# A two-layer hybrid decoder trunk on one core: VectorE's waits moved to where their data is read

## The chip, the cores and the metric

One core of a Trainium2 chip runs the whole program. The metric is the device time of one execution in microseconds (us); less is better.

## The reference

A decoder trunk of two layers over 256 tokens of width 1024, all float32. Each layer normalises its input, projects it once, and gives the columns to four mixers of width 256: MLA attention, NSA attention (compressed, selected and window branch), a gated linear recurrence (RG-LRU) and a Mamba-2 state-space mixer (SSD). Each mixer's output is normalised, and one output projection adds them to the residual. Then a SwiGLU feed-forward follows, dense in layer 0, top 2 of 8 experts in layer 1.

```python
for l in range(DEPTH):
    h = rms_norm(h_res, norm_mix[l])
    u = h @ w_in[l]
    y_a = mla_mixer(u[..., :o1], cos_m, sin_m, ...)
    y_b = nsa_mixer(u[..., o1:o2], cos_n, sin_n, ...)
    y_c = rglru_mixer(u[..., o2:o3], lru_conv_w[l], lru_conv_b[l], ...)
    y_d = ssd_mixer(u[..., o3:], ssd_conv_w[l], ssd_conv_b[l], ...)
    y = jnp.concatenate([rms_norm(y_a, g[0]), rms_norm(y_b, g[1]), rms_norm(y_c, g[2]), y_d], axis=-1)
    h_res = h_res + y @ w_out[l]
    h = rms_norm(h_res, norm_ffn[l])
    f = swiglu(h, ...) if l % 2 == 0 else moe_ffn(h, ...)
    h_res = h_res + f
```

Both causal convolutions are depthwise with four taps: `y[t] = b + sum_k w[k] * x[t + k - 3]`. The rotations (rope) turn pairs of columns, `x1*c - x2*s` and `x2*c + x1*s`. Each attention branch is a softmax whose output is divided by the row's sum.

## The kernel before

The order of each engine's work is written out by hand: one program each for TensorE, ScalarE, VectorE, GpSimd and SyncE, held together by semaphores. Tokens lie in two blocks of 128 (`tb`).

**Weights.** SyncE loads all large weights, 1 MB at a time, into a ring of 7 slots and waits before each load until VectorE is through with the slot. Float32 products are made of three products of rounded parts: ScalarE copies a slot to `w_hi` (L1290, L1317), VectorE writes the rest to `w_lo` (L1726, L1749), and TensorE multiplies hi by hi, hi by lo and lo by hi (L440 to L442). Activations are split the same way (`hT_hi`, `hT_lo`; VectorE's part is L1705). The unit in which the engines hand this on is the slot (`split`).

**The mixer of a layer.** TensorE makes the projections (L571, L574 and L440 to L442 with `hT`), transposes and up-projections; VectorE rotates queries and keys (`rope`), convolves (`conv`), and evicts. Then a loop over `n` in 0 to 9 takes the eight attention tiles `AJ`: MLA, selected, window and compressed, two token blocks each. In step `n` TensorE makes the scores of tile `n` (L684), then the product of probabilities and values of tile `n-2` (`products`, L724), then turns the probabilities of tile `n-1` (L699). VectorE adds the mask and takes the row extreme (`score_rows`, L1975), ScalarE takes the exponentials (`exps`, L1446) and evicts the turned probabilities (L1457), and VectorE scales the product by the reciprocal of the row's sum (`outputs`, L1990 to L1998; for win and cmp it is added to `ob` in L2001). `score_rows(n)` overwrites the buffer of tile `n-2` and so waits until ScalarE has evicted its turned probabilities.

**Other work in that loop.** VectorE: at `n` = 0 step sizes and the argument of the gelu (L2069 to L2077); at 1 the decay argument of the recurrence (L2082); at 2 the compressed keys' eviction (L2057) and the convolution of channel groups 4 and 5 (L1912 first tap, L1915 the other three), for which ScalarE's Silu (L1490) waits; at 3 keys (L2089) and four chained instructions of the recurrence (L2095 to L2100); at 4 the copy of x (L2032), `xdt` (L2034), the negated sums `nacs` (L2038) and the decay arguments (L2045, L2048), for which ScalarE's Exp waits (L1497, L1498); at 5 decays times C.B (L2110), which TensorE's `ssd_products` (L797, L800) reads; at 6 the skip and more of the recurrence; at 7 to 9 normalised outputs and the scans (L2156), with TensorE's sum of squares (L808) in between. TensorE also makes the decay sums (L776 to L778) and C.B (L787). The output projection has four units: unit 0 starts at 137 us in layer 0, unit 2 at 153 us behind the recurrent group's normalisation (L2161 to L2167, ScalarE L1526).

**Banks.** TensorE writes four PSUM banks in turn for VectorE and four for ScalarE. `bank(0)` waits until VectorE's count `dve_took` says that the bank of four before is free.

**How VectorE's instructions are held apart.** [...] `link(ins)` counts the instruction on a semaphore and waits for that count at once: the next instruction starts only when this one is done. `signal` does this with a semaphore that another engine also waits for, and `take_bank` with the count of emptied banks. Nearly every VectorE instruction of the mixer has one of the three, whether the next one reads its result or not:

```python
def link(ins):
    chain[0] += 1
    ins.then_inc(dve_chain, 1)
    dve.wait_ge(dve_chain, chain[0])
```

Where an instruction already has a semaphore and another engine has to be told too, a copy of one column into `flag` tells it: seven times in each layer's mixer (L1902, L2007, L2054, L2058, L2090, L2114, L2162) and after each token block in `add_sums` (L1739), which adds the projection to the residual (L1738). TensorE's transposes of the sums (L400, L892) wait for `half_added`, ScalarE's squares (L1275) for the flag.

## Time and profile before

| | |
|---|---|
| median of 3 runs | 1543.26 us (1540.25 to 1544.19) |
| profiled execution | span 1539.3 us; no time of its own beside the span |
| instructions | 20186 |
| TensorE busy | 1499.1 us, 97% |
| VectorE busy | 1241.3 us, 81%, 1292 instructions |
| ScalarE busy | 1008.8 us, 66% |
| mean DMA rate | 289 GB/s |

The page's curve over 40 slices shows four parts: the mixer of layer 0 (to about 164 us), the dense feed-forward, the mixer of layer 1 (about 411 to 553 us) and the experts. In the mixers' second halves DMA is nearly silent and the granted TensorE clock dips; in the experts DMA, TensorE and VectorE are all above 90%. "Busy" counts an instruction from its start to its acknowledged end, so two that overlap can follow each other faster than their durations say.

### The profile page before, as it was taken

The numbers are of one execution on the slowest core, as the hardware profiler recorded it, in microseconds if no ns is written. First come the engines' busy times: TensorE is split into PE (matmuls) and PEld (weight loads), VectorE is DVE, ScalarE is ACT, GpSimd is POOL, SyncE is SP. The second block draws the span as 40 slices with busy tenths as digits, with TensorE's granted clock in tenths as the row PEclk, the third lists the DMA queues.
The fourth block names the chain that finished last, engine by engine and source line by source line (L and its number), as shares of the span: only waits on it lengthen the run. The fifth ranks groups of instructions, "written<-read, shape, count | busy, mean of one in ns | idle before, by whom it ended". The sixth has DMA issues, their size and how long they took to land.

```text
span 1539.3 us, 20186 instructions
## 1 busy us (share of the span) xinstructions
PE 1499.1 (97%) x7411; PEld 1255.5 (82%) x7411; DVE 1241.3 (81%) x1292; ACT 1008.8 (66%) x932; POOL 78.0 (5%) x115
## 2 busy tenths in 40 slices
PE   8999999999999999999999999999999999999996
PEld 6977788888798778878888888888888888888885
DVE  6787644445568879999898888898899889889986
ACT  6475534444446657777777777777777777778764
POOL 3101000000000010000000000000000000000000
PEclk9997999999999999999999999999999999999999
DMA  9702755555440149999999999999999999999991
GB/s 323 234 1 75 232 187 179 190 192 190 164 165 1 56 162 386 393 363 381 395 388 350 396 394 346 394 396 347 393 396 345 395 396 342 396 397 345 394 396 73
DMA packets 189820, 444.23 MB, mean 289 GB/s; under 512 B 9697, under 2 KB 15982, under 8 KB 189758
## 3 DMA queue, kind: packets, MB, share of 16 engines
q1 hardware_dynamic: 185206, 427.81, 75.7%
q0 software_dynamic: 4528, 15.58, 3.8%
q8 instruction: 39, 0.64, 0.2%
q14 instruction: 23, 0.19, 0.0%
q10 hardware_dynamic: 24, 0.01, 0.0%
HBM read 435.51 MB, written 7.86 MB: 288 GB/s over the span
## 4 chain that ended last, share of the span: by engine, by line
PE 91%; DVE 5%; ACT 2%; issue 1%; DMA 0%; SPq 0%; POOL 0%; POOLq 0%; DVEq 0%; ACTq 0%
PE bank L441 27%; PE bank L442 26%; PE bank L440 26%; PE bank L571 2%; PE bank L497 2%; PE bank L574 1%; PE bank L724 1%; DVE work L1975 1%; ACT work L1446 0%; DVE w_lo L1726 0%; PE bank L942 0%; PE bank L665 0%; DVE work L1915 0%; PE bank L797 0%; PE bank L602 0%
## 5 line engine op out<-in xcount | busy, mean ns | idle before, releaser
L1749 DVE TENSOR_TENSOR w_lo<-ring,w_hi 128x2048 fp32r<-128x2048 f32 x372 | 846.5, 2290 | 176.8 <-ACT w_hi L1317 175.9
L1317 ACT ACTIVATE w_hi<-ring 128x2048 fp32r<-128x2048 f32 x372 | 711.8, 1916 | 223.6 <-PE bank L440 223.6
L441 PE MATMUL bank<-w_hi,xT_hi 128*128 128x512 f32 x896 | 353.5, 395 | 0.5 <-DVE xT_lo L2335 0.5
L442 PE MATMUL bank<-w_hi,xT_lo 128*128 128x512 f32 x896 | 349.5, 390 | 0.0
L440 PE MATMUL bank<-w_lo,xT_hi 128*128 128x512 f32 x896 | 239.9, 389 | 0.0
L441 PE MATMUL bank<-w_hi,hidT_hi 128*128 128x512 f32 x560 | 220.8, 394 | 2.8 <-DVE hidT_lo L1756 2.8
L442 PE MATMUL bank<-w_hi,hidT_lo 128*128 128x512 f32 x560 | 218.4, 390 | 0.0
L440 PEld LDWEIGHTS bank<-w_lo,xT_hi 128*128 128x128 f32 x896 | 168.2, 188 | 35.5
L441 PEld LDWEIGHTS bank<-w_hi,xT_hi 128*128 128x128 f32 x896 | 168.2, 188 | 34.5 <-DVE xT_lo L2335 0.7
L442 PEld LDWEIGHTS bank<-w_hi,xT_lo 128*128 128x128 f32 x896 | 168.4, 188 | 33.8
L441 PE MATMUL bank<-w_hi,hT_hi 128*128 128x512 f32 (+2 forms) x384 | 148.7, 390 | 5.5 <-DVE hT_lo L1705 2.7
L440 PE MATMUL bank<-w_lo,hidT_hi 128*128 128x512 f32 x560 | 149.4, 389 | 0.0
L442 PE MATMUL bank<-w_hi,hT_lo 128*128 128x512 f32 (+2 forms) x384 | 147.1, 386 | 0.0
L441 PEld LDWEIGHTS bank<-w_hi,hidT_hi 128*128 128x128 f32 x560 | 105.2, 188 | 24.6 <-DVE hidT_lo L1756 3.4
L440 PEld LDWEIGHTS bank<-w_lo,hidT_hi 128*128 128x128 f32 x560 | 105.1, 188 | 22.3
L442 PEld LDWEIGHTS bank<-w_hi,hidT_lo 128*128 128x128 f32 x560 | 105.2, 188 | 21.3
L1323 ACT ACTIVATE hidT_hi<-bank 128x512 fp32r<-128x512 f32 x70 | 41.2, 599 | 101.7 <-PE bank L497 101.7
L1726 DVE TENSOR_TENSOR w_lo<-ring,w_hi 128x2048 fp32r<-128x2048 f32 (+1 forms) x34 | 77.3, 2283 | 25.0 <-ACT w_hi L1290 24.6
L440 PE MATMUL bank<-w_lo,hT_hi 128*128 128x512 f32 (+2 forms) x384 | 92.5, 380 | 0.0
L441 PEld LDWEIGHTS bank<-w_hi,hT_hi 128*128 128x128 f32 x384 | 73.7, 192 | 20.7 <-issue 4.6
L442 PEld LDWEIGHTS bank<-w_hi,hT_lo 128*128 128x128 f32 x384 | 73.7, 192 | 13.6
L1290 ACT ACTIVATE w_hi<-ring 128x2048 fp32r<-128x2048 f32 (+1 forms) x34 | 64.2, 1901 | 27.6 <-PE bank L440 16.4
(377 smaller groups left out, 1309.6 us busy)
## 6 DMA issues: line engine op xcount, KB each, us to landing
ring<-in_moe_w_gate_dram SPq DMA_DIRECT2D x112, 1024.0 KB, 9.5
ring<-in_moe_w_up_dram SPq DMA_DIRECT2D x112, 1024.0 KB, 9.4
ring<-in_moe_w_down_dram SPq DMA_DIRECT2D x112, 1024.0 KB, 9.1
ring<-in_ffn_w_gate_dram SPq DMA_DIRECT2D x14, 1024.0 KB, 5.1
ring<-in_ffn_w_up_dram SPq DMA_DIRECT2D x14, 1024.0 KB, 5.1
ring<-in_ffn_w_down_dram SPq DMA_DIRECT2D x14, 1024.0 KB, 4.9
ring<-in_w_in_dram SPq DMA_DIRECT2D x12, 1024.0 KB, 6.1
ring<-in_w_out_dram SPq DMA_DIRECT2D x8, 1024.0 KB, 7.7
```

The lines of the kernel that those rows point to most:

```text
L440: return pe.matmul(o, x_hi, w, start=False, stop=stop)
L441: pe.matmul(o, x_hi, w, start=start, stop=False)
L442: return pe.matmul(o, x_lo, w, start=False, stop=False)
L497: mm = pe.transpose(banks[2 + v][:, f * P:(f + 1) * P], hid[:, v, f * P:(f + 1) * P], ident[:, :])
L571: mm = pe.matmul(b[i][:, 0:S], wk, hT_hi[:, 4 * h + k, :], start=start and not low, stop=stop and low)
L574: pe.matmul(b[i][:, 0:S], wk, hT_lo[:, 4 * h + k, :], start=False, stop=False)
L724: mm = pe.matmul(b[:, h * HD:(h + 1) * HD], probT[0:rows, n % 2, i * P:(i + 1) * P], v, start=(kb == 0), stop=(kb == nb - 1))
L1290: act.activation(dst[:, :, 0:n], slot_k(p)[:, :, 0:n], ACT.Copy).then_inc(hi_ready, 1)
L1317: act.activation(w_hi[:, (base + at) % SPLIT, :], ring[:, i, :], ACT.Copy).then_inc(hi_ready, 1)
L1323: act.activation(hidT_hi[:, v, :], banks[2 + v][:, :], ACT.Copy).then_inc(hidT_hi_ready, 1)
L1726: dve.tensor_tensor(dst[:, :, 0:n], slot_k(p)[:, :, 0:n], hi[:, :, 0:n], ALU.subtract)\
L1749: dve.tensor_tensor(w_lo[:, v, :], ring[:, (base + at) % RING, :], w_hi[:, v, :].bitcast(F32), ALU.subtract).then_inc(lo_ready, 1)
```

## The change

`step(ins)` counts an instruction on `dve_chain` without waiting, `after(made)` waits for such a count, `tell` is `signal` without the wait, and `empty_bank` is `take_bank` without it. Waits then stand in front of the instruction that reads the data. Where another engine waited for a flag copy, it waits for the count of emptied banks that TensorE's program notes in `mark` (`latT`, `ckv`, `cmp`, `dec`, `cb`, `lsq`, `pv`), or for `half_added`. `conv` goes tap by tap over its channels, each tap waiting for the same channel's tap before. The four products of `rope` are unlinked. `weights_of` takes the reciprocal and the gate out of `outputs` and stands before `score_rows`. At `n` = 4 `xdt` moves behind the decay arguments; at `n` = 0 the product of the step sizes moves behind the gelu's first square. ScalarE's and TensorE's own instructions and their order stay as they are.

```diff
+            def step(ins):
+
+                chain[0] += 1
+                ins.then_inc(dve_chain, 1)
+                return chain[0]
+
+            def after(made):
+                dve.wait_ge(dve_chain, made)
...
+            def tell(ins, name, s):
+
+                counts[name] = counts.get(name, 0) + 1
+                ins.then_inc(s, 1)
...
+            def empty_bank(ins):
+
+                ins.then_inc(dve_took, 1)
...
+                after(chain[0])
                 for i, (a, t) in enumerate(((v[0], cos), (v[1], sin), (v[1], cos), (v[0], sin))):
-                    link(dve.tensor_tensor(r[i], a, t, ALU.mult))
-                link(dve.tensor_tensor(v[0], r[0], r[1], ALU.subtract))
+                    made = step(dve.tensor_tensor(r[i], a, t, ALU.mult))
+                after(made)
+                step(dve.tensor_tensor(v[0], r[0], r[1], ALU.subtract))
                 return dve.tensor_tensor(v[1], r[2], r[3], ALU.add)
...
-                        signal(dve.tensor_tensor(r, r, banks[4 + 2 * tb + half][:, :], ALU.add), "half", half_added)
-                    signal(dve.tensor_copy(flag[:, 0:1], ones[:, 0:1]), "res", res_ready)
+                        dve.tensor_tensor(r, r, banks[4 + 2 * tb + half][:, :], ALU.add).then_inc(half_added, 1)
...
+                dve.wait_ge(nsa_roped, counts["nsa_roped"])
                 v = utok[:, :, QR + KVR:QR + KVR + ROPE]
...
-                    for i in range(lo, hi):
-                        link(dve.tensor_scalar(dst[:, i, :], raw[:, i, 0:S], pcol(l, w, i), pcol(l, bias_, i),
-                                               ALU.mult, ALU.add))
-                        for t in range(1, 4):
...
+                    made = {}
+                    for t in range(4):
+                        for i in range(lo, hi):
+                            if t == 0:
+                                ins = dve.tensor_scalar(dst[:, i, :], raw[:, i, 0:S], pcol(l, w, i), pcol(l, bias_, i),
+                                                        ALU.mult, ALU.add)
+                            else:
+                                after(made[i])
...
+                            if (t, i) != (3, hi - 1):
+                                made[i] = step(ins)
                     return ins
...
+                dve.wait_ge(dve_took, took[0])
+                tell(conv(xb, lraw, "lcw", "lcb", 2, 0, 2), "lru_conv", lru_conv)
...
+                def weights_of(n):
+
+                    br, tb = AJ[n]
+                    dve.wait_ge(exp_ready, 8 * l + n + 1)
+                    weighed[n] = step(dve.reciprocal(coef[:, n, :], rsum[:, n, :]))
...
                 for n in range(len(AJ) + 2):
+                    if n >= 2:
+                        weights_of(n - 2)
                     if n < len(AJ):
                         score_rows(n)
                     if n == 4:
...
+                        for tb in range(TB):
+                            step(dve.tensor_tensor(xdt[:, tb, :].rearrange("p (h d) -> p h d", h=SSD_H),
...
                     if n == 2:
                         b = filled()
-                        take_bank(dve.tensor_copy(ckv[0:NC, :], b[0:NC, 0:2 * HD]))
-                        signal(dve.tensor_copy(flag[:, 0:1], ones[:, 0:1]), "cmp", cmp_ready)
-                        signal(conv(xbc, xraw, "scw", "scb", 6, 4, 6), "ssd_conv", ssd_conv)
+                        empty_bank(dve.tensor_copy(ckv[0:NC, :], b[0:NC, 0:2 * HD]))
+                        tell(conv(xbc, xraw, "scw", "scb", 6, 4, 6), "ssd_conv", ssd_conv)
```

On the other engines only waits are renamed, for example:

```diff
-                        act.wait_ge(ssd_vec, 4 * l + 3)
+                        act.wait_ge(dve_took, mark["dec", l])
...
-                        act.wait_ge(res_ready, 2 + tb + 1)
+                        act.wait_ge(half_added, 4 + 2 * tb + 2)
```

`take_bank` stays for `nacs` and for the win and cmp outputs; `link` stays where the next instruction reads the result (L2076, L2095 to L2098, L2153, the reciprocal before L2167). A wait on `dve_took` stands in front of the product with `zs`.

## Rows read from the trace of the kernel before

**Rows 1.** the page, busy time, share of the span and instructions of each engine

```profile
PE 1499.1 (97%) x7411; PEld 1255.5 (82%) x7411; DVE 1241.3 (81%) x1292; ACT 1008.8 (66%) x932; POOL 78.0 (5%) x115
```

**Rows 2.** busy time in stretches: length, then each engine's busy us (instructions), granted clock, DMA share, GB/s

```profile
600.00:1500.00 900.00, 898.82 (x4120) 744.55 (x4119) 808.36 (x547) 670.28 (x443) 31.83 (x16) 1.00 1.02 380
...
60.00:80.00 20.00, 20.00 (x138) 16.72 (x138) 18.55 (x43) 4.63 (x12) 0.00 (x0) 1.00 0.33 122
```

**Rows 3.** who waited for whom, TensorE, layer 0, 84 to 160 us: us, times, longest

```profile
PE bank L776 <- DVE work L1975: 1.8, 1, 1.8
PE bank L808 <- ACT hn L1516: 1.2, 1, 1.2
PE bank L441 <- ACT w_hi L1290: 1.1, 1, 1.1
PE bank L441 <- ACT work L1457: 0.8, 1, 0.8
PE bank L724 <- ACT work L1457: 0.6, 1, 0.6
PE bank L724 <- DVE work L2048: 0.2, 1, 0.2
```

**Rows 4.** the same view, layer 1, 477 to 560 us: the row that differs

```profile
PE bank L724 <- DVE work L2048: 0.3, 1, 0.3
```

**Rows 5.** VectorE in order of time (start, us, engine, line, operation, tiles); durations of two lines

```profile
9.31 0.88 DVE L1705 SCALAR_TENSOR_TENSOR hT_lo<-bank,par,hT_hi 128x256 fp32r<-128x256 f32 x2 [4.08 <-ACT hT_hi L1300]
...
9.31 1.40 DVE L1705 SCALAR_TENSOR_TENSOR hT_lo<-bank,par,hT_hi 128x256 fp32r<-128x256 f32 x3 [4.08 <-ACT hT_hi L1300]
...
L1705 DVE SCALAR_TENSOR_TENSOR hT_lo<-bank,par,hT_hi x24: 475/478/484, 9.3 to 410.1; 128x256 fp32r<-128x256 f32 x24
...
609.72 6.69 DVE L1749 TENSOR_TENSOR w_lo<-ring,w_hi 128x2048 fp32r<-128x2048 f32 x3
...
L1749 DVE TENSOR_TENSOR w_lo<-ring,w_hi 128x2048 fp32r<-128x2048 f32 x372 | 846.5, 2290 | 176.8 <-ACT w_hi L1317 175.9
```

**Rows 6.** timeline of VectorE and ScalarE, layer 0, 93 to 111 us; idle time and its releaser in brackets

```profile
93.39 0.15 DVE L2058 COPY flag<-ones 128x1 f32<-128x1 f32 x1
93.58 0.41 DVE L1912 TENSOR_SCALAR work<-work,par 128x256 f32<-128x256 f32 x1
...
95.79 1.28 ACT L1490 ACT_TABLE_LOAD   x1
97.60 1.49 ACT L1490 ACTIVATE work<-work 128x1536 f32<-128x1536 f32 x1 [0.53 <-DVE work L1915]
...
102.90 0.57 ACT L1457 ACTIVATE work<-bank 128x512 f32<-128x512 f32 x1
...
103.78 0.29 DVE L1975 CUSTOM_DVE_ANT_0 work<-bank,cbias 128x128 f32<-128x128 f32 x1
...
105.47 0.89 DVE L2034 TENSOR_TENSOR work<-work 128x256 f32<-128x256 f32 x2
...
110.40 1.06 ACT L1497 ACTIVATE work<-work 128x1024 f32<-128x1024 f32 x1 [0.63 <-DVE flag L2054]
```

**Rows 7.** timeline of VectorE and TensorE, layer 0, output projections

```profile
146.08 0.15 DVE L2162 COPY flag<-ones 128x1 f32<-128x1 f32 x1
...
153.01 0.47 PE L441 MATMUL bank<-w_hi,hT_hi 128*128 128x512 f32 x1 [1.07 <-ACT w_hi L1290]
```

**Rows 8.** timeline of VectorE and ScalarE, layer 1, sums behind the output projection

```profile
551.52 0.15 DVE L1739 COPY flag<-ones 128x1 f32<-128x1 f32 x1
...
551.71 1.06 ACT L1275 ACTIVATE hn<-xres 128x1024 f32<-128x1024 f32 x1 [6.36 <-DVE flag L1739]
```

**Rows 9.** busy time in stretches: first output projection; the same 92 matmuls of both layers

```profile
137.18:142.90 5.72, 5.71 (x24) 4.39 (x24) 5.58 (x7) 2.44 (x2) 0.00 (x0) 1.00 0.28 77
115.59:135.47 19.88, 19.88 (x92) 18.00 (x93) 11.50 (x44) 11.42 (x30) 0.94 (x2) 0.57 0.00 1
508.41:521.81 13.40, 13.40 (x92) 12.39 (x93) 11.37 (x43) 11.33 (x30) 0.94 (x2) 0.87 0.00 1
```

More of the change, by code:

```diff
@@ L671, in scores @@
                     if br == "cmp":
-                        pe.wait_ge(cmp_ready, 2 * l + 2)
+                        pe.wait_ge(dve_took, mark["cmp", l])
                     per = 4 if br == "cmp" else 512 // nk
@@ L706, in products @@
                     if br == "cmp":
[L707 removed]
+                        pe.wait_ge(dve_took, mark["ckv", l])
                     if n == 0:
@@ L2002, in outputs @@
                         if n == len(AJ) - 1:
-                            signal(ins, "o", o_ready)
+                            tell(ins, "o", o_ready)
                         else:
-                            link(ins)
-                    if n == 1:
-                        signal(dve.tensor_copy(flag[:, 0:1], ones[:, 0:1]), "o", o_ready)
+                            step(ins)
                 def turned_output(grp):
@@ L2031, in _ @@
                         b = filled()
[L2032 to L2036 removed]
+                        empty_bank(dve.tensor_copy(xtok[:, :, :], b[:, :].rearrange("p (t c) -> p t c", t=TB)))
                         b = filled()
@@ L2044, in _ @@
                                 h = 2 * hp + i
-                                link(dve.scalar_tensor_tensor(out=dec0[:, h, :], in0=b[:, i * S:(i + 1) * S],
-                                                              scalar=nacs[:, 0, h:h + 1], in1=dbound[:, :],
-                                                              op0=ALU.add, op1=ALU.min))
+                                dve.scalar_tensor_tensor(out=dec0[:, h, :], in0=b[:, i * S:(i + 1) * S],
+                                                         scalar=nacs[:, 0, h:h + 1], in1=dbound[:, :],
+                                                         op0=ALU.add, op1=ALU.min)
                                 ins = dve.scalar_tensor_tensor(out=dec1[:, h, :], in0=b[:, i * S + P:(i + 1) * S],
@@ L2127, in _ @@
                                                       op0=ALU.add, op1=ALU.mult))
                         dve.wait_ge(lru_act, 5 * l + 1)
-                        link(dve.scalar_tensor_tensor(out=lgate[:, :, :], in0=lgate[:, :, :], scalar=1.0, in1=g,
+                        step(dve.scalar_tensor_tensor(out=lgate[:, :, :], in0=lgate[:, :, :], scalar=1.0, in1=g,
                                                       op0=ALU.add, op1=ALU.mult))
+                        after(skipped)
                         for tb in range(TB):
@@ L2155, in _ @@
                         for i in range(2):
-                            link(dve.tensor_tensor_scan(la[:, i, :], lt2[:, i, :], lb[:, i, :], 0.0, ALU.mult, ALU.add))
-                        signal(dve.scalar_tensor_tensor(out=lgate[:, :, :], in0=lgate[:, :, :], scalar=0.5, in1=la[:, :, :],
+                            scanned = step(dve.tensor_tensor_scan(la[:, i, :], lt2[:, i, :], lb[:, i, :], 0.0, ALU.mult,
+                                                                  ALU.add))
+                        after(scanned)
+                        tell(dve.scalar_tensor_tensor(out=lgate[:, :, :], in0=lgate[:, :, :], scalar=0.5, in1=la[:, :, :],
                                                         op0=ALU.mult, op1=ALU.mult), "lru_vec", lru_vec)
@@ L2160, in _ @@
                         b = filled()
-                        take_bank(dve.tensor_scalar(lrstd[:, :], b[:, 0:S], EPS, None, ALU.add))
-                        signal(dve.tensor_copy(flag[:, 0:1], ones[:, 0:1]), "lru_vec", lru_vec)
+                        empty_bank(dve.tensor_scalar(lrstd[:, :], b[:, 0:S], EPS, None, ALU.add))
                     if n == 9:
```

211 lines of the change are left out of this document (93 added, 118 removed).

## The prediction

> **What bounds the kernel now.** I read the page first: TensorE is busy 97% of the span [rows 1]. Then the long stretch behind the second mixer: in 900 us TensorE is idle for 1.2 us [rows 2]. The change touches nothing there, so it keeps its length and only starts earlier or later. The projections at the head of a mixer are the same: between 60 and 80 us TensorE is never idle, while VectorE has some idle time of its own [rows 2]. What VectorE saves in front of 80 us is therefore worth nothing; its cover is TensorE's queue, and if that were gone the rotations and convolutions there would count (some 50 links, 6 us a layer by the price below). What remains is the attention, scan and state-space part of each mixer and its output projections, about 84 to 164 us in layer 0 and 477 to 553 us in layer 1. So I asked for TensorE's waits there: in layer 0 they add up to 5.7 us [rows 3]. Layer 1 repeats the rows except the one on the projection weights (none) and the last of them, 0.3 us [rows 4]: 4.7 us. **Only these gaps, the tail of layer 1 and the clock can give time back**: an upper bound of 10.4 us before the clock.
>
> **What one link costs.** A link makes the next VectorE instruction wait until the previous one has been acknowledged. The kernel has both kinds side by side: of the hT_lo instructions (478 ns each), the two of a pair carry no wait and both are over after 0.88 us, so the second starts 0.40 us after the first; the third stands behind a wait and all are over after 1.40 us, so it starts 0.52 us after the second [rows 5]. [...] Does a wait that is already satisfied cost anything? The three w_lo instructions wait on ScalarE's semaphore each; they take 6.69 us together, with 2.29 us for the last that leaves 2.20 us from start to start [rows 5], so a satisfied wait leaves the overlap in place. I take 0; the bound above is a link's 0.12 us.
>
> [...]
>
> **Part by part, layer 0; layer 1 has the same rows 392.9 us later.**
> 1. *Scores 0 and 1, the small block between.* Four links go from VectorE's queue in front of the exponentials of scores 1, and one bank link: 5 x 0.12 = 0.6 us. ScalarE and the scores 2 follow, 0.6 us earlier. The reciprocal of output 0 moves into VectorE's idle time there: another 0.2 us.
> 2. *Scores 2, convolution 4 to 6.* One bank link, one link on the copy, the flag copy (0.19 us from its start to the next one's [rows 6]) and seven links inside the convolution go. Tap by tap over two channels, each tap waits for the instruction before last, which ended by then, so the waits are satisfied. 0.12 + 0.12 + 0.19 + 7 x 0.12 = 1.3 us; with part 1, VectorE ends the convolution 1.9 us earlier. But ScalarE then is late: its table load in front of the Silu runs until 97.07 us, 0.53 us before the convolution ends [rows 6], and moves up only with part 1's 0.6 us. **Silu starts 1.1 us earlier, not 1.9**, and so does all behind it on ScalarE.
> 3. *Scores 4.* VectorE starts them at 103.78 us; ScalarE's eviction that they wait for ends at 103.47 us [rows 6]. VectorE's own chain gets 2.5 us shorter, ScalarE's 1.1 us plus what it waits less for scores 3. So scores 4 start about 1.35 us earlier, held by ScalarE. TensorE stands 1.8 us for their bank [rows 3]: 0.45 us of it stays.
> 4. *Decays.* xdt moves behind the decay block (two instructions in 0.89 us [rows 6]), seven links go (0.84 us), the flag copy too (0.19 us; ScalarE waits for it [rows 6]). The decays are ready 1.35 + 0.9 + 0.8 + 0.2 = 3.3 us earlier. ScalarE can't take them so soon: it still has two evictions and the squares. It does the Exp about 2 us earlier, and exponentials 5 about 2.9 us. That closes TensorE's gaps of 0.2 and 0.6 us [rows 3]. From here on TensorE is the bound, without a gap, until 135 us; the weights of each output now stand before the scores (0.3 us), under TensorE's work. Their wait for the exponentials holds nothing up: the scores behind it wait for an eviction that ScalarE does after these.
>  Parts 1 to 4: 1.35 + 0.2 + 0.6 = **2.2 us**; layer 1, with 0.3 for 0.2, **2.3 us**. Bounds: 0.8 us (the two small gaps alone, the first held by ScalarE) and 2.6 us (all three).
> 5. *Output projections, layer 0.* VectorE's chain leads from outputs 6 over the scan, the rstd of the recurrent group and its reciprocal to TensorE's 1.07 us gap before 153.01 us [rows 7]. Links that go: outputs 6, turned output 3, between the two scans, the gate after them, lrstd, output 7, the pair into yT: 7 x 0.12 = 0.84 us, and the flag copy [rows 7], 0.19 us: **1.0 us**. Bounds 0.2 (copy alone) and 1.1 us (the gap). Kept waits (reciprocal, nacs, win and cmp banks) save nothing. TensorE then runs without a gap to 164 us.
> 6. *Output projections, layer 1.* No such gap, since TensorE ran at 1.2 GHz there; only the wait for the squares counts, 3 x 0.12 = **0.4 us** (bounds 0 and 1.2).
> 7. *Sums of layer 1.* ScalarE waits for the flag copy that follows two sums [rows 8]; now it waits for the second sum. One link and the copy: **0.3 us** (bounds 0.1 and 0.5). In layer 0 the same place is under ScalarE's weight splits and TensorE: 0.
> 8. Added waits (nsa_roped behind the split of p+9, dve_took before the first convolution and before the zs product) take the place of links at once before the same readers: 0. No DMA moves to another queue; SyncE's loads wait for w_lo and move up with it.
>
> Sum: 2.2 + 1.0 + 2.3 + 0.4 + 0.3 = **6.2 us**. The profiled execution has no time of its own but its span, 1539.3 us, which would become 1533.1 us; the median of the runs is 4.0 us above the span, and 1543.3 - 6.2 = **1537.1 us** (-0.4%). The kernel's three runs lie 3.9 us apart, so 0.3% (4.6 us) is about what can be told from no change, and this forecast lies only just beyond.
>
> **Rivals.**
> - *ScalarE and TensorE's order hold the first part* (0.18). The gap before scores 4 hardly shrinks, because VectorE, ScalarE and TensorE take turns without slack. For it: 0.31 us of slack on ScalarE [rows 6]. Against: ScalarE itself waits 0.53 us for the convolution. Gain 0.8 x 2 + 1.0 + 0.7 = 3.3 us: 1540.0 us.
> - *Links are free* (0.10), the change does not do what it says: what is left is flag copies, xdt and the reciprocals out of the way. Scores 4 start 0.4 us earlier, the two small gaps close: 1.2 us a layer, plus copies of 0.2 us at two places: 2.8 us, 1540.5 us. Against it rows 5.
> - *TensorE keeps its clock* (0.14). The same 92 matmuls take 19.88 us in layer 0 at a mean granted clock of 0.57 and 13.40 us in layer 1 at 0.87 [rows 9]: in layer 0 the clock fell to 1.2 GHz near 117 us, after the gaps before scores 4 and exponentials 5, and rose near 133 us. With the gaps mostly gone it may not fall or rise as early as in layer 1: 6.5 us more, 1530.6 us. For it: the gaps are the ones that the change closes; against: small matmuls keep the array little used with or without gaps.
> - *Slower: the clock falls for longer* (0.08). Starting earlier, layer 1 gets layer 0's long stretch, 6.5 us, and in both layers it holds through the first output projection: 5.7 us at 2.4 GHz [rows 9], twice that at 1.2 GHz, less the rest of the gap behind it (1.2 us for L808 [rows 3], 0.7 us counted): 5.0 us each. 6.5 + 10 - 6.2 = 10.3 us more than before: 1553.6 us. It decides once more than 6.2 us is lost to the clock; 12 us of work at 1.2 GHz do that.
> - The forecast has 0.50.
>
> **How the numbers follow.** Forecast and clock rival are faster by over 0.3%, except about a tenth of the forecast, where the gain is 3.5 to 4.6 us; part of the first rival reaches 4.6 us as well. Faster 0.61, within 0.3% 0.31, slower 0.08. The bounds of the parts add to 2.1 and 8.1 us, so the forecast's own range is 1535 to 1541 us. The range for 8 in 10 takes in both small rivals at the top with the runs' scatter, 1542, and the clock rival at the bottom, 1530.
>
> **What would show it.** Right: the seven flag copies a layer are gone; convolution 4 to 6 takes 3.1 us from first start to last end instead of 4.0; second of two unlinked 256-column instructions 0.40 us after the first; TensorE's wait for scores 4 falls from 1.8 to about 0.5 us and the gaps of 0.2 and 0.6 us vanish; the gap before the third output projection in layer 0 shrinks to some 0.4 us; the expert stretch keeps its length. Wrong: spacing unchanged (links free), the 1.8 us gap still there (rival 1), or a granted clock in the two stretches of rows 9 that is far from 0.57 and 0.87, which would move the time by more than all links.

## The result, and the profile after

| | before | after |
|---|---|---|
| median of 5 executions each, us | 1543.26 (1540.25 to 1548.48) | 1530.54 (1528.52 to 1531.07) |
| profiled execution, span, us | 1539.3 | 1529.4 (time 1530.98) |
| VectorE busy, instructions | 1241.3, 1292 | 1217.5, 1272 |

The ratio is 0.9914, 95% interval 0.9892 to 0.9936: 12.7 us less, where 6.2 were forecast. The page of after, in answer to [rows 1], then the stretches of [rows 2]:

```profile
PE 1493.3 (98%) x7411; PEld 1250.6 (82%) x7411; DVE 1217.5 (80%) x1272; ACT 1008.5 (66%) x932; POOL 77.9 (5%) x115
```

```profile
600.00:1500.00 900.00, 898.82 (x4122) 744.51 (x4121) 806.73 (x540) 670.29 (x443) 31.86 (x16) 1.00 1.01 377
60.00:80.00 20.00, 20.00 (x140) 16.72 (x139) 14.32 (x37) 4.83 (x11) 0.00 (x0) 1.00 0.35 129
```

The expert stretch is the same to the hundredth. At the head of the mixer TensorE is as full as before. So the time has to come from the places that the prediction looked at. TensorE's waits there, in answer to [rows 3], layer 0, 84 to 160 us:

```profile
PE bank L724 <- ACT work L1461: 1.7, 1, 1.7
PE bank L440 <- DVE hT_lo L1727: 1.3, 1, 1.3
PE bank L777 <- DVE work L1993: 0.8, 1, 0.8
PE bank L440 <- ACT w_hi L1294: 0.5, 1, 0.5
PE bank L440 <- ACT work L1461: 0.3, 1, 0.3
```

The wait for scores 4 fell from 1.8 to 0.8 us. The waits of 0.2 and 0.6 us are gone, and the one on the projection weights is half of what it was. But a wait of 1.7 us in front of products 6 is new in this view. (The wait of 1.3 us on hT_lo lies behind the mixer; before had it too, 1.37 us at 167.95 us, outside this window.) Without it the waits add up to 3.3 us against 5.7, so 2.4 us less, while the layer became more than nine shorter. The timeline says where. First TensorE at the head of the attention in each trace, before and then after:

```profile
82.93 1.16 PE L684 MATMUL bank<-work 96*128 96x128 f32 x8 [0.86 <-ACT work L1436]
```

```profile
81.68 1.16 PE L684 MATMUL bank<-work 96*128 96x128 f32 x8 [0.87 <-ACT work L1440]
```

After is 1.25 us ahead here, ahead of any edit that was given a price. This offset can't be put down to the change: in the experiments below the same matmul starts at 83.2 and 83.0 us in two variants of after (e3, e14), and at 81.8 us in two variants of before that leave the head as it is (e10, e13). The rows of after that answer to [rows 6], [rows 7] and [rows 8]: the last convolution, table load and Silu, scores 4, the Exp of the decays, the third output projection, and the sums of layer 1:

```profile
91.74 0.72 DVE L1931 TENSOR_SCALAR work<-work,par 128x256 f32<-128x256 f32 x2
92.38 2.44 DVE L1935 SCALAR_TENSOR_TENSOR work<-work,par 128x256 f32<-128x256 f32 x6
...
94.11 1.28 ACT L1494 ACT_TABLE_LOAD   x1
95.41 1.48 ACT L1494 ACTIVATE work<-work 128x1536 f32<-128x1536 f32 x1
...
101.31 0.29 DVE L1993 CUSTOM_DVE_ANT_0 work<-bank,cbias 128x128 f32<-128x128 f32 x1 [0.35 <-ACT work L1461]
...
107.21 1.04 ACT L1501 ACTIVATE work<-work 128x1024 f32<-128x1024 f32 x1
...
142.28 0.47 PE L440 MATMUL bank<-w_hi,hT_hi 128*128 128x512 f32 x1 [0.52 <-ACT w_hi L1294]
...
537.28 2.47 DVE L1762 TENSOR_TENSOR xres<-xres,bank 128x512 f32<-128x512 f32 x4
...
538.59 1.06 ACT L1279 ACTIVATE hn<-xres 128x1024 f32<-128x1024 f32 x1 [5.97 <-DVE xres L1762]
```

Less the offset, scores 4 start 1.2 us earlier (103.78 to 101.31) and the third output projection 9.5 us earlier (153.01 to 142.28). In between lie the matmuls of [rows 9]. They begin with products 4, for which TensorE waits 0.62 us in before; in after they run from there to the same matmul, layer 0 and layer 1. First the row of before:

```profile
115.59 1.08 PE L724 MATMUL bank<-work 128*128 128x64 f32 x8 [0.62 <-ACT work L1457]
```

```profile
112.15:125.73 13.58, 11.88 (x93) 10.82 (x93) 10.15 (x44) 11.20 (x30) 0.94 (x2) 1.00 0.01 1
495.56:509.83 14.27, 12.57 (x94) 11.36 (x94) 10.33 (x44) 11.20 (x30) 0.94 (x2) 0.95 0.00 1
```

**Layer 0's stretch took 19.88 us at a granted clock of 0.57 and now takes 13.58 us at 1.00: 6.3 us of the 9.9 us by which the two profiled spans differ.** Layer 1's had been at 0.87 and is 0.9 us longer, with a wait of 1.7 us in it. The trace's record of the clock puts one long stretch of before at a granted clock of 0.50, and nothing of that length anywhere in after. The record is a share of full speed, and no run shows a frequency: the 2.4 and 1.2 GHz of the prediction stand for 1.00 and 0.50. At 0.50 the 128x512 matmuls of before start 0.43 us apart (L441 and L442, 533.12 to 535.68 us, 1.2 columns a ns), at 1.00 0.23 us apart (539.73 to 541.32 us). The first row is before, right up to the fall, the second the stretch itself:

```profile
110.00:116.64 6.64, 5.80 (x47) 5.50 (x47) 6.12 (x28) 4.13 (x11) 0.81 (x2) 1.00 0.01 2
116.64:133.71 17.07, 17.07 (x73) 15.62 (x72) 10.54 (x36) 11.42 (x30) 0.94 (x2) 0.50 0.00 0
```

After has short stretches at half clock (0.50) instead:

```profile
126.01:129.42 3.41, 3.08 (x10) 2.33 (x9) 3.38 (x5) 2.20 (x3) 0.00 (x0) 0.50 0.01 2
508.30:515.13 6.83, 6.83 (x24) 5.44 (x23) 5.23 (x7) 3.07 (x4) 0.00 (x0) 0.50 0.00 0
```

A word on names, since the recorded texts below differ from the kernel here. The wait of 0.62 us stands in front of products 4 and the wait of 0.2 us in front of products 3, by the kernel's own `n`: a group of eight records in L724 has one block of keys (`n` 2 or 4), one of sixteen has two (`n` 3 or 5). The recorded expectations say products 5 and products 4 for the two. "The wait for scores 4" is TensorE's in front of the second pair of decay sums, whose bank VectorE frees with scores 4.

So two questions stood: is the clock's part an effect of the change or the luck of one profile, and if an effect, of which edit?

### The profile page after: what moved, and what is told of

Its sections match the earlier page's. It is cut to its first block, busy times and chain, and to the rows that moved or that the text cites. A ratio compares the mean times of both kernels' runs of the same rounds, so it can differ in the third digit from the quotient of the medians.

```text
span 1529.4 us, 20064 instructions
## 1 busy us (share of the span) xinstructions
PE 1493.3 (98%) x7411; PEld 1250.6 (82%) x7411; DVE 1217.5 (80%) x1272; ACT 1008.5 (66%) x932; POOL 77.9 (5%) x115
## 4 chain that ended last, share of the span: by engine, by line
PE 92%; ACT 4%; DVE 3%; issue 1%; DMA 0%; SPq 0%; POOL 0%; POOLq 0%; DVEq 0%; ACTq 0%
PE bank L440 27%; PE bank L441 27%; PE bank L439 26%; PE bank L570 3%; PE bank L496 2%; PE bank L573 1%; PE bank L724 1%; PE bank L684 1%; ACT work L1450 1%; ACT w_hi L1294 0%; PE bank L734 0%; ACT work L1461 0%; PE bank L946 0%; PE bank L699 0%; PE bank L602 0%
## 5 line engine op out<-in xcount | busy, mean ns | idle before, releaser
L441 PE MATMUL bank<-w_hi,xT_lo 128*128 128x512 f32 x896 | 349.5, 390 | 0.0
L441 PE MATMUL bank<-w_hi,hidT_lo 128*128 128x512 f32 x560 | 218.4, 390 | 0.0
L441 PEld LDWEIGHTS bank<-w_hi,xT_lo 128*128 128x128 f32 x896 | 168.4, 188 | 33.8
L441 PE MATMUL bank<-w_hi,hT_lo 128*128 128x512 f32 (+2 forms) x384 | 147.2, 387 | 0.0
L441 PEld LDWEIGHTS bank<-w_hi,hidT_lo 128*128 128x128 f32 x560 | 105.2, 188 | 21.3
L441 PEld LDWEIGHTS bank<-w_hi,hT_lo 128*128 128x128 f32 x384 | 74.0, 193 | 13.7
```

The costliest lines, as they stand in the source:

```text
L441: return pe.matmul(o, x_lo, w, start=False, stop=False)
```

## The experiments

Fifteen runs were made in four sets; three of them (e5, e6, e12) are the two kernels once more. The kernel before ran beside every set, 88 times, and once more as e5. These 89 executions fall into three groups: 33 from 1535.3 to 1539.2 us (median 1537.3), 50 from 1540.1 to 1544.4 (median 1542.5), 6 from 1547.0 to 1549.0 (median 1548.4). The profiles fit this: the execution of 1537.3 us has no stretch of 17 us at half clock, those of about 1540 to 1543 us have one. An execution without a profile is judged by its time alone. **One such stretch costs 5.2 us**, and before has at least one in 56 of 89 executions. The kernel after was run 12 times: 1528.5 to 1531.1 us, median 1530.1.

The mark above which an execution counts as one with the stretch is 1539.6 us for the kernels made from before, 1537 for e2, and 1534 for after and the others made from it: 5.2 us on top of 1530 are only 1535. "Without" is the median of the executions below the mark.

| kernel | waits of TensorE, us: scores 4 / products 4 | above the mark | clock 0.990 or less | median | without |
|---|---|---|---|---|---|
| before | 1.8 / 0.62 | 56 of 89 | 57 | 1542.2 | 1537.3 |
| e1, both filled | 0.6 / none | 0 of 12 | 1 | 1537.6 | 1537.6 |
| e9, first filled | 0.6 / 0.62 | 4 of 12 | 4 | 1537.2 | 1536.5 |
| e10, later filled | 1.8 / none | 0 of 12 | 1 | 1535.7 | 1535.7 |
| e13, one flag less | 1.8 / 0.43 | 0 of 12 | 0 | 1536.1 | 1536.1 |
| e7, all flags less | 1.5 / 0.43 | 0 of 10 | 1 | 1535.0 | 1535.0 |
| e8, taps only | 1.3 / 0.62 | 5 of 12 | 6 | 1536.6 | 1535.7 |
| e15, early edits only | 1.8 / 0.62 | 5 of 12 | 5 | 1537.8 | 1537.2 |
| after | 0.8 / none | 0 of 12 | 0 | 1530.1 | 1530.1 |
| e2, after with links | 1.5 / none | 0 of 6 | 0 | 1533.2 | 1533.2 |
| e3, scores 4 late | 1.7 / none | 1 of 6 | 0 | 1530.8 | 1530.6 |
| e11, decays late | 0.8 / 0.37 | 0 of 6 | 0 | 1530.3 | 1530.3 |
| e14, decays later | 0.8 / 0.64 | 3 of 9 | 3 | 1532.3 | 1531.3 |
| e4, after filled | none / none | 0 of 6 | 0 | 1528.3 | 1528.3 |

The column of the clock counts the executions whose mean granted clock is 0.990 or less; in before they are the same ones, but for three. It is a second sign, since the mark is a mild one for a kernel that is somewhat quicker. The five executions of before in the result all lie in the upper two groups, which is why the ratio of that comparison is at the large end.

### Filling TensorE's waits in the kernel before (e1)

```diff
 products(n):
+    if n == 4: keep_busy(b, 1)
 ssd_sums(), before the first matmul:
+    if hp == 0: keep_busy(b, 3)
```

> The kernel before, with four dummy matmuls a layer for TensorE alone: three groups of the filler that the kernel has elsewhere stand in front of the first matmul of the sums, and one in front of products 4, where TensorE waits 1.8 us and 0.2 us. VectorE's and ScalarE's work is untouched and nothing is left out. Clock theory (the gaps of TensorE in the first layer let the clock fall for 17 us, and closing them gave half the gain): the granted clock between 115 and 135 us is above 0.8 where it was 0.57, and the kernel is 4 to 8 us faster, near 1537 us. Chance theory (the clock falls there or not whatever stands in the gaps): the clock of that stretch is as low as before, and the time is within 1 us of before or slower by the fillers' 1 to 2 us.

1537.58 us (1534.66 to 1539.45, 12), ratio to before 0.9974 (0.9958 to 0.9989). Not one execution is above 1539.6 (one, 1539.45 us, is at a clock of 0.990), where before has 11 of 17 in the same set. The granted clock between 115 and 135 us is 0.87 in the profile. VectorE's work was not touched. So TensorE's waits bring the stretch on, not something of VectorE's; the chance theory, in which the gaps don't matter, is out. The size was overrated, 3.0 us below before's median of the same set where 4 to 8 were expected: the fillers take away the long stretch and give back nothing else.

The filler under `n == 4` did not meet the wait of 0.2 us, which is still in the trace. It stands where the 0.62 us were (e1, TensorE):

```profile
110.32 2.00 PE L726 MATMUL bank<-work 128*128 128x64 f32 x16 [0.22 <-DVE work L2052]
...
115.00 0.70 PE L665 MATMUL bank<-cbias,ident 128*128 128x256 f32 x2
115.60 1.10 PE L726 MATMUL bank<-work 128*128 128x64 f32 x8
```

### Links back into the kernel after (e2)

```diff
 def step(ins):          +    dve.wait_ge(dve_chain, chain[0])
 def tell(ins, name, s): +    dve.wait_ge(s, counts[name])
 def empty_bank(ins):    +    dve.wait_ge(dve_took, took[0])
```

> The kernel after, in which every step, tell and emptied bank waits at once for its own instruction again, so nearly all of VectorE's links are back; the flag copies stay gone, the new order of xdt, the weights and the taps stays. Nothing is left out. Link theory (0.12 us a link, 2.2 us a layer, 1 us at the output projections): VectorE has the 0.52 us spacing again, TensorE waits about 1.5 us for the first sums, and the kernel is 4 to 5 us slower than after by the gaps, and up to 7 us more if the clock falls with them: 1535 to 1542 us. Links-are-free theory: within 1 us of after, 1530.5 us.

1533.16 us (1532.12 to 1535.32, 6): 3.1 us more than after, where 4 to 5 were expected. In the trace the last convolution has its spacing of before again (e2, VectorE):

```profile
92.24 0.86 DVE L1934 TENSOR_SCALAR work<-work,par 128x256 f32<-128x256 f32 x2
93.14 3.09 DVE L1938 SCALAR_TENSOR_TENSOR work<-work,par 128x256 f32<-128x256 f32 x6
```

From first start to last end 3.99 us, against 3.08 us in after. TensorE waits 1.5 us for scores 4 again. Links are not free; they are worth 3.1 us here. The rest of the gain stays in this kernel, the absence of the long stretch too.

### Scores 4 delayed in the kernel after (e3)

```diff
 score_rows(n), first:
+    if n == 4: 7 x link(dve.tensor_copy(flag[:, 0:1], ones[:, 0:1]))
```

> The kernel after with seven linked flag copies (0.19 us each, 1.3 us) in VectorE's queue in front of scores 4, once a layer. Nothing is left out. Clock theory: TensorE's wait for the first sums goes from 0.8 back to about 2.1 us, and with that gap the clock falls again for a long stretch in layer 0: 2.6 us by the gaps and 5 to 8 us by the clock, 1538 to 1541 us. Chance theory: only the gaps, at most 2.6 us, 1533 us, with the clock as in after.

1530.79 us (1528.74 to 1535.26, 6). TensorE's wait for scores 4 is 1.7 us, nearly what before had, and the profile has no half clock in layer 0 at all. The clock theory in its first form, that this large gap was the one, expected 1538 to 1541 us and finds no support here. But one execution of the six, 1535.26 us at a clock of 0.991, stands 4.1 us above the next and 4.7 above the median of the rest (0.995 to 0.997). That is about the size of one long stretch; it has no profile, so it is not shown that the large gap alone never brings one.

### What is left of the waits filled in the kernel after (e4)

```diff
 products(6):
-    keep_busy(b, 3)
+    keep_busy(b, 6)
 ssd_sums(), before the first matmul:
+    if hp == 0: keep_busy(b, 2)
```

> The kernel after with two groups of the filler in front of the first matmul of the sums (a wait of 0.8 us) and six instead of three in front of products 6 (a wait of 1.7 us), in both layers. TensorE alone has more to do; nothing is left out. Clock theory: what is left of half clock at 126 us and at 508 us (3.4 and 6.8 us long) vanishes, 2 to 5 us faster than after, 1526 to 1528 us. Chance theory: same as after within 1 us, the low stretches only sit elsewhere.

1528.29 us (1527.64 to 1530.98, 6), 1.8 us below after's median of 12, where 2 to 5 were expected. The stretch at 126 us is gone from the profile; two short ones of 3.4 us in layer 1 stay. Two of six executions have a mean granted clock of 0.998, which after never reached (0.991 to 0.996). It is the quickest kernel of the study, by little.

### Both kernels profiled again (e5, e6)

> The kernel before, profiled once more, unchanged, to see how its stretches at half clock differ from one execution to the next. If the gaps of TensorE set them (they are the same 1.8, 1.2, 1.1, 0.9, 0.8, 0.6 and 0.2 us in every execution), the long stretch of 17 us at 117 us is there again, within some 2 us. If it is chance, the stretches lie elsewhere and have other lengths, and their sum goes with the time: 1537 to 1548 us.

> The kernel after, profiled once more, unchanged. If the new order of the work sets the stretches at half clock, they are again one of 3.4 us near 126 us, one of 6.8 us near 508 us and one of 3.4 us near 549 us. If it is chance, they lie elsewhere or are gone, and the time is between 1527 and 1532 us.

The kernel before took 1537.30 us in this execution. The same 1.8 us wait stands in front of 103 us, but this time the clock fell right behind it and came back at once (e5; the wait lies in the first row, the last two are the matmuls of [rows 9]):

```profile
98.00:106.17 8.17, 6.30 (x52) 5.68 (x52) 7.65 (x29) 6.86 (x19) 0.00 (x0) 1.00 0.01 2
106.17:109.58 3.41, 3.41 (x19) 3.38 (x18) 3.13 (x9) 0.72 (x3) 0.00 (x0) 0.50 0.00 0
116.36:130.64 14.28, 12.27 (x93) 10.86 (x93) 12.08 (x45) 11.31 (x30) 0.94 (x2) 0.98 0.01 2
503.58:517.02 13.44, 11.99 (x93) 10.76 (x93) 11.32 (x44) 11.31 (x30) 0.94 (x2) 1.00 0.01 1
```

So the forecast's 19.88 us for layer 0 was one of two outcomes of the same program. In the other it takes 14.28 us. Among them TensorE waits 1.4 us in front of products 6: that wait is not new in after; in the profile of before half clock had hidden it.

The same trace shows one way in which an execution escapes. The short fall made TensorE's matmuls behind 106 us longer (the eight of products 2 take 1.81 us, 1.00 in the first profile), and so products 4 came without their wait (e5, TensorE; 115.59 us and 0.62 us of wait in the first profile):

```profile
116.36 1.10 PE L724 MATMUL bank<-work 128*128 128x64 f32 x8
```

It is not the only one: layer 1 of this trace and both layers of e15 have the 0.62 us and no fall within 13 us behind it. After repeated itself: 1530.16 us, half clock near 125 and 511 us again (3.4 us each, where the first profile had 6.8 us at 508), no long stretch.

### Flags alone (e7), taps alone (e8)

```diff
 e7, the seven places and the copy in add_sums:
-    signal(dve.tensor_copy(flag[:, 0:1], ones[:, 0:1]), ...)
     and the reader waits for the semaphore of the instruction before
 e8: conv() as in the change, all else as before
```

> The kernel before with the seven flag copies a layer taken out and ScalarE and TensorE waiting for the semaphores of the instructions before them instead; every link and the order of VectorE's work stay. Nothing is left out. By the terms of the forecast: 0.3 us a layer in front of the first sums (0.19 us flag, less of it where ScalarE holds), the flag in front of the decays 0.2 us, 0.2 us at the output projections of the first layer and 0.2 us at the sums of the second: 1 to 1.5 us faster than before at an equal clock. Rival (the flags and the order carried most of the gain, since the kernel with its links back lost only 2.6 us of it): 3 us or more at an equal clock.

> The kernel before with the convolutions alone tap by tap, each waiting for the instruction that it reads and not for the one before it; all else keeps its links. Nothing is left out. Forecast: seven links (0.84 us) less in convolution 4 to 6, of which ScalarE's table load lets 0.53 us a layer through, and nothing from the convolutions before 80 us: 0.5 to 1.1 us faster than before at an equal clock. Rival (what is saved before 80 us counts too): some 20 links more, 2.4 us a layer, 3 us or more faster.

Flags alone: 1535.01 us (1532.75 to 1536.05, 10), ratio 0.9954 (0.9938 to 0.9971), none with a long stretch. Against the lower group of before it gains 2.3 us, between the two expectations. Taps alone: 1536.57 us, ratio 0.9979 (0.9956 to 1.0002): 5 of 12 executions from 1540.16 to 1547.81. Without them 1535.7 us, a gain of 1.6 us and not the 0.5 to 1.1 expected. Its profile has the long stretch in layer 1, right behind the same place, and the stretch has the same length (e8):

```profile
494.00:501.69 7.69, 6.80 (x54) 6.22 (x53) 7.03 (x33) 4.72 (x16) 0.96 (x2) 1.00 0.01 2
501.69:518.76 17.07, 17.07 (x70) 14.94 (x68) 9.79 (x30) 10.89 (x28) 0.94 (x2) 0.50 0.00 0
```

Flags against taps pointed at a later gap than the one for scores 4: the wait in front of products 4 is 0.43 us in e7 and 0.62 us in e8, and the falls of before and e8 come 1 to 2 us behind it.

### Which gap: one filled at a time (e9, e10)

```diff
 e9, ssd_sums(), before the first matmul:
+    if hp == 0: keep_busy(b, 3)
 e10, products(n):
+    if n in (4, 5): keep_busy(b, n - 3)
```

> The kernel before with three dummy matmuls of TensorE in front of the first matmul of the sums, in both layers, and no others: they fill 1.2 us of the wait of 1.8 us and leave the later ones. Nothing is left out. What the runs so far show: the kernel before comes at 1537, 1542 or 1547 us, by how many stretches of 17 us at half clock an execution has (none, one, two); the profiles with one show it fall 1 to 2 us behind the wait of 0.62 us in front of products 5. First-gap theory (the wait of 1.8 us lets the clock fall): no more than 1 execution in 10 is above 1539.5 us, and the median is near 1537 us. Later-gap theory (the wait of 0.62 us does): if that wait is still there, half of the executions or more lie at 1540 us and above.

> The kernel before with one dummy matmul in front of products 4 and two in front of products 5, in both layers: they fill the waits of 0.22 and 0.62 us and leave that of 1.8 us. Nothing is left out. Later-gap theory: no more than 1 execution in 10 is above 1539.5 us, and the median is near 1537 us. First-gap theory: as the kernel before, two thirds of the executions above 1539.5 us, median near 1542 us.

e9: 1537.22 us (1535.51 to 1547.57, 12), ratio 0.9990 (0.9970 to 1.0010); four executions with a long stretch, two of them by their times with both layers' (1547.3 and 1547.6). That is more than the first-gap theory allowed and less than the half that the later-gap theory expected. The filler had closed most of the large wait; the small one is there and the stretch follows it (e9, waits from 98 to 118 us, then the clock):

```profile
PE bank L724 <- ACT work L1459: 0.6, 1, 0.6
PE bank L778 <- DVE work L1977: 0.6, 1, 0.6
```

```profile
117.10:134.17 17.07, 17.07 (x73) 15.59 (x72) 10.41 (x34) 11.42 (x30) 0.94 (x2) 0.50 0.00 0
```

e10: 1535.72 us (1533.26 to 1538.87, 12), ratio 0.9967 (0.9953 to 0.9981), none above 1539.6 (one of 1538.53 us has a clock of 0.989 and may be one), with the wait of 1.8 us untouched, against 16 of 23 of before in the same set. Its one filler stands in front of products 4 and closes the 0.62 us; the two meant for the later products stand where TensorE did not wait, and the 0.2 us in front of products 3 stay as well:

```profile
PE bank L778 <- DVE work L1977: 1.8, 1, 1.8
PE bank L726 <- DVE work L2050: 0.2, 1, 0.2
```

**The small wait of 0.62 us in front of products 4 is what the long stretch needs; the large one in its full length is not.** With the small one, before, e8, e9 and e15 have the stretch in a third to six tenths of the executions. Without it, e10 and e1 have it in two of 24 at most, and e1 is e9 with one filler more, on just this wait. Two things stay open. Every kernel that had the stretch also has 0.5 us or more of the wait for scores 4, since no run closed that one wholly and left the small one. And e9's 4 of 12 against 16 of 23 of before in its set may be chance or may say that the large wait makes the stretch more frequent.

### One flag less, and the gap put back into the kernel after (e13, e11, e14)

```diff
 e13, before: the flag behind the decays goes
-    act.wait_ge(ssd_vec, 4 * l + 3)
+    act.wait_ge(dve_took, mark["dec", l])
 e11 (8 copies), e14 (11 copies), after: between the decays of the two pairs
+    if hp == 1: 8 or 11 x link(dve.tensor_copy(flag[:, 0:1], ones[:, 0:1]))
```

> The kernel before with one flag copy a layer less: the one behind the decays, where ScalarE now waits for the emptied bank itself. Every link, the other flags and the order stay; nothing is left out. Later-gap theory: ScalarE's exponentials of the decays and exponentials 5 come 0.2 us earlier, TensorE's wait in front of products 5 falls from 0.62 to 0.43 us as with all flags gone, and with it most of the executions above 1539.5 us go: at most 2 in 10 of them, median near 1537 us, while an execution without a long stretch gains 0.4 us at most. Rival (the wait must be closed wholly, or another flag did it): half or more of the executions still at 1540 us and above.

> The kernel after with eight linked flag copies (0.19 us each, 1.5 us) in VectorE's queue between the decays of the two pairs of heads, once a layer, so that ScalarE has the decays and with them exponentials 5 later, and TensorE waits in front of products 5 again. Nothing is left out. Later-gap theory: with a wait of 0.5 us or more there, executions above 1534 us come back (one long stretch at half clock costs 5 us), in half of them or more. First-gap theory: none of them, only the waits themselves, up to 2 us over the two layers: 1531 to 1533 us.

> The kernel after with eleven linked flag copies (2.1 us) instead of eight between the decays of the two pairs of heads, once a layer. With eight TensorE's wait in front of products 5 was 0.37 us; it should now be about 0.9 us. Nothing is left out. If a wait there is enough to bring the long stretch at half clock, a third or more of the executions are above 1534 us; if it takes the wait of 1.8 us ahead of it as well (which this kernel does not have), none are, and the median is 1531 to 1532 us.

e13: 1536.07 us (1533.92 to 1538.93, 12), ratio 0.9971 (0.9955 to 0.9988). One copy of one element less, twice in the kernel, and the wait is

```profile
PE bank L724 <- ACT work L1458: 0.4, 1, 0.4
```

and no execution has the long stretch, against 13 of 26 of before in the same set. That is 4.0 us at the median against this set and 6.1 us against all executions of before. Without a stretch it gains 1.2 us, where 0.4 was the bound. The offset of some 1.2 us at the head, which comes and goes among the variants of either kernel, is of that size, so this is not settled.

e11: 1530.25 us, a wait of 0.37 us and no stretch in six. e14: 1532.26 us (1530.52 to 1538.78, 9); three executions at 1535.98, 1536.24 and 1538.78, and the profile is one of them (e14: the waits, then before and in the fall):

```profile
PE bank L777 <- DVE work L1993: 0.8, 1, 0.8
PE bank L724 <- DVE work L2134: 0.6, 1, 0.6
```

```profile
109.00:116.24 7.24, 6.53 (x52) 6.24 (x53) 6.28 (x31) 5.13 (x18) 0.92 (x1) 1.00 0.01 2
116.24:133.31 17.07, 17.07 (x70) 14.94 (x69) 8.09 (x29) 10.42 (x24) 0.94 (x2) 0.50 0.00 0
```

So with a wait of 0.64 us at that place the stretch comes into the kernel after, links gone and flags gone, with 0.8 us in place of 1.8 us ahead of it. The 0.2 us in front of products 3 are back too in e14 and not in e11, but e7 and e13 have them without the stretch. With 0.37 and 0.43 us it never came, in 28 executions of e7, e11 and e13.

### More of after, and the early edits alone (e12, e15)

> The kernel after, unchanged, in more executions, beside the same executions of the kernel before. If the change took the long stretches at half clock away, none of ten or more executions is above 1533.5 us, and their median is 1530.5 us; if the seven so far were lucky, one or more lie at 1535 us. It also tells whether the filler in the kernel after, 1528.3 us, gains anything.

> The kernel before with the change's edits in front of 84 us alone (the rotations, the evictions of the projections, the latent norms, the first three convolutions, the compressed inputs), some 50 links a layer; all behind stays as before, flags included. Nothing is left out. Forecast: nothing, since TensorE's queue covers it: executions without a long stretch lie at 1537 us within 0.5 us as before, and two thirds have a long stretch (median 1542 us). Rival (the head of the mixer counts): 1535.5 us or less in the executions without a long stretch.

e12: 1529.98 us (1528.59 to 1530.69, 6), none above 1533.5: after has no lucky median, in 12 executions by now. e15: 1537.76 us (1535.68 to 1549.16, 12), ratio 1.0002 (0.9977 to 1.0028), five of twelve with a long stretch, 1537.2 us without. Some 50 links a layer in front of 84 us are worth nothing, as forecast.

## Why the prediction was right and where it failed

**What it got right.** The gaps for scores 4 and behind moved as forecast. Less the offset of 1.25 us: the convolution starts 0.6 us earlier (forecast 0.6) and takes 3.08 us (3.1); the Silu starts 0.9 us earlier (1.1) and stands directly behind its table load, held by ScalarE; scores 4 start 1.2 us earlier (1.35); the Exp of the decays 1.9 us (2). Of the 1.8 us wait 0.8 stay, not 0.45: scores 4 gain 0.13 us less than forecast, and TensorE arrives at the wait 0.16 us earlier as well. Part 7 holds: ScalarE takes the first half 1.31 us behind the start of the sums, where it took 1.62 us [rows 8]. Early edits are worth nothing (e15).

**The price of a link** holds: the same eight instructions of the convolution take 3.99 us with their seven links (e2) and 3.08 us without (after), 0.91 us less, 0.13 us a link. A satisfied wait costs nothing there: the six later taps of after take 2.44 us, 0.39 us from start to start, and the hT_lo pair without a wait has 0.40 us [rows 5]. The 0.12 us that all parts use is the difference of [rows 5], 0.52 less 0.40 us, at one shape; that it holds for any shape no run shows. The runs show it for the shapes that lost links: the four products of a rotation, three links less, at 128x32 and 128x128, before and then after:

```profile
61.47 0.86 DVE L1717 TENSOR_TENSOR work<-work,trig 128x32 f32<-128x32 f32 x4
...
74.14 1.27 DVE L1717 TENSOR_TENSOR work<-work,trig 128x128 f32<-128x128 f32 x4
```

```profile
57.95 0.49 DVE L1740 TENSOR_TENSOR work<-work,trig 128x32 f32<-128x32 f32 x4
...
70.37 0.90 DVE L1740 TENSOR_TENSOR work<-work,trig 128x128 f32<-128x128 f32 x4 [1.43 <-ACT work L1425]
```

That is 0.37 us for three links at both; at 128x48 it is 0.38 (0.94 to 0.56 us), at 128x64 0.39 (1.01 to 0.62 us). At 128x512 the second of two sums starts 0.72 us after the first in before (two of 0.68 us in 1.40 us) and 0.60 us after it in after (four in 2.47 us). At 128x32 a product takes 0.18 to 0.19 us and the next starts 0.10 us after it without a link, 0.08 us before its end, and 0.22 us after it with one, 0.03 us behind its end.

Rival 2, links are free, is refuted by e2: 3.1 us come back with them, where the forecast had 3.4 (6.2 less the rival's 2.8).

**The sum without the long stretch** is 7.2 us (1537.3 to 1530.1) against 6.2: flags and order are worth 4.1 us and not 2.8 (1537.3 to e2's 1533.2), links 3.1 and not 3.4. Short stretches at half clock and the offset at the head lie in these medians too, so how the 1.0 us too little divides is not shown. Part 5 was too high: the gap before the third output projection went from 1.07 to 0.52 us, and 1.0 us was counted.

**The step that failed** is the one that made the sum against the profiled execution, with its clock kept: the clock's term was put at nothing, and it is worth 4.9 to 5.5 us of the 12.7. In the prediction's words, *TensorE keeps its clock* was a rival with 0.14, "against: small matmuls keep the array little used with or without gaps". The trace shows of it that the eight 128x64 matmuls at 115.59 us, 1.08 us in all, start 0.12 us apart, where those with eight times the columns (128x512) start 0.23 us apart; what was concluded from it for the clock was the author's estimate. The runs show otherwise: the gap of 0.62 us, counted at 0.6 us of gain, opens the way to 17 us at half clock, at 5.2 us each time. The rival's price, 6.5 us, held for the two profiles (6.3 us). Its chance was far too low, and it put the cause on the large gap as well, which e10 shows not to be enough by itself. It came true on top of the forecast: 7.2 us, and 4.9 us between the median of before and its lower group, give 12.1; the five executions of the first comparison, none of them in the lower group, make it 12.7. That the rival's 1530.6 us is met within 0.1 us is luck in part, since its two terms, 6.2 and 6.5, were off by about 1 us in opposite ways.

A second step failed with it: "from here on TensorE is the bound, without a gap, until 135 us". At full clock TensorE waits 1.7 us in front of products 6 (1.4 us in e5). The profile of before could not show it, since the half clock had stretched the work in front over it. And the spread of the three times, 3.9 us, and the 4.0 us between the median and the profiled span were read as scatter. An execution's time is only 1.5 to 1.7 us above its own span in every later run, so the rest was a difference between executions, and the first sign of several outcomes.

**Open.** Why the same program falls in one execution and not in the next, and why some falls are over after 3.41 us (e5 at 106 us; layer 1 of before, whose clock in [rows 9] is 0.87, and of e9) while others last 17.07. The profiles that were taken show a wait of 0.62 to 0.65 us for products 4 eleven times. Five times no fall came within 13 us behind it. The four falls that came 1.05 to 1.8 us behind its end lasted 17.07 us, the two that came 0.8 and 0.9 us behind it lasted 3.41 us; six are too few to make a rule of it. The fall of e5 has other work behind it (19 matmuls in 3.41 us against 73 in 17.07), but no run varied the work. The 1.8 us of e4 rest on six executions.

## What to carry to other kernels

Profile a kernel more than once when its times spread by more than a few tenths of a per cent, and look at the granted clock of each stretch before any sum is made against one profile: a stretch at a granted clock of 0.50 was here one outcome of several that a wait of TensorE of 0.62 us opened, and it hid the wait of 1.4 us that full clock showed (e5). The wait of 0.62 us, ahead of the 92 matmuls of [rows 9], cost many times its length, 5.2 us, each time the stretch followed; closing it with a few dummy matmuls, or by one flag copy less on the way to it, is a cheap first test. Links of VectorE counted here only where VectorE's chain leads to a wait of TensorE: 50 of them a layer gave nothing, and all of them together 3.1 us.

## What the runs showed of the hardware

- The long stretches at half clock (granted clock 0.50) have the same length, 17.07 us, in all four profiles that have one: layer 0 of before, e9 and e14, layer 1 of e8. In each the fall came 1 to 2 us behind the end of the wait of 0.62 or 0.64 us.
- The longer wait did not bring the long stretch by itself: behind 1.8 us for scores 4 there were 3.41 us of half clock (e5) or none (before, e10, e13). Behind 0.62 us for products 4 there were 17.07 us, or 3.41 (layer 1 of before and of e9), or no fall within 13 us (layer 1 of e5 and e14, layer 0 of e8, both layers of e15). With 0.37 and 0.43 us no execution of 28 had a long stretch, by their times.
- One flag copy of one element, 0.19 us of VectorE, in front of ScalarE's Exp: the median of the kernel before falls by 4.0 us in its own set, 6.1 us against all its executions.
- A link, a wait of VectorE for the instruction just issued, cost 0.12 to 0.13 us at 128x32, 128x48, 128x64, 128x128, 128x256 and 128x512; a wait that was already satisfied left the spacing at 0.39 us (128x256), where it is 0.40 us with no wait and 0.52 us with a link.
